# A hybrid decoder trunk in split float32: normed x handed to the matmuls tile by tile at two stage changes, and first chunks multiplied by pieces of their operand

## The edit

At two stage changes (v = 5, layer 0's mixer, and v = 6, layer 1's first projection), VectorE multiplies each tile of x by the norm and the scale in one instruction, ScalarE adds the shift and rounds to xhi in one activation per tile, and VectorE makes xlo from the scaled tile, the shift and xhi. The separate steps (norm over four tiles, scale and shift split over two engines, copy to xhi) go there. The other stages keep their halves. In every first chunk with `ready`, TensorE now takes each piece of xhi against whi and wlo before it waits for the next piece, and the pieces of xlo come behind; before, all of whi came first, one output tile after the other. The semaphores' counts follow. The load of ScalarE's Sqrt table moves ahead of the two Squares of the gated norm.

```diff
-            def against_hi(w, first, last, wait=False):
+            def in_parts():
+                for p, ks in enumerate(x_parts(ready)):
+                    pe.wait_ge(sem["xs_hi"], x_before(ready) + p + 1)
+                    for w in (whi, wlo):
+                        if p == 0 and w is wlo:
+                            pe.wait_ge(sem["lo_ready"], n + 1)
+                        for j, out in enumerate(outs):
+                            for k in range(KT)[ks]:
+                                pe.matmul(out, w[slot][:, k, j * P:(j + 1) * P], hi(k), start=w is whi and k == 0, stop=False)
+                for p, ks in enumerate(x_parts(ready)):
+                    pe.wait_ge(sem["xs_lo"], x_before(ready) + p + 1)
+                    for j, out in enumerate(outs):
+                        for k in range(KT)[ks]:
+                            ins = pe.matmul(out, whi[slot][:, k, j * P:(j + 1) * P], lo(k), start=False, stop=k == KT - 1)
+                return ins
+            def against_hi(w, first, last):
                 for j, out in enumerate(outs):
                     for k in range(nk):
-                        if wait and j == 0 and k % HT == 0:
-                            pe.wait_ge(sem["xs_hi"], 2 * ready - 1 + k // HT)
                         ins = pe.matmul(out, w[slot][:, k, j * P:(j + 1) * P], hi(k), start=first and k == 0,
                                         stop=last and k == nk - 1)
                 return ins
-            def against_lo(last, wait=False):
+            def against_lo(last):
                 for j, out in enumerate(outs):
                     for k in range(nk):
-                        if wait and j == 0 and k % HT == 0:
-                            pe.wait_ge(sem["xs_lo"], 2 * ready - 1 + k // HT)
                         ins = pe.matmul(out, whi[slot][:, k, j * P:(j + 1) * P], lo(k), start=False,
                                         stop=last and k == nk - 1)
                 return ins
-            against_hi(whi, first, False, bool(ready))
-            if not ready:
-                against_lo(False)
+            if ready:
+                if between:
+                    between()
+                in_parts().then_inc(sem["w_used"], 1)
+                return
+            against_hi(whi, first, False)
+            against_lo(False)
             if between:
                 between()
             pe.wait_ge(sem["lo_ready"], n + 1)
-            ins = against_hi(wlo, False, last and not ready)
-            if ready:
-                ins = against_lo(last, True)
-            ins.then_inc(sem["w_used"], 1)
+            against_hi(wlo, False, last).then_inc(sem["w_used"], 1)
...
         PAIRS = [slice(k, k + MT) for k in range(0, KT, MT)]
+        TILES = [slice(k, k + 1) for k in range(KT)]
+        BY_TILE = (5, 6)
+        def scaled_before(m):
+            return (0, 2, 2 + KT, 2 + 2 * KT)[m]
+        def h_before(m):
+            return (0, 2, 3, 4)[m]
+        def acts_before(m):
+            return (0, 2, 2, 2)[m]
+        def x_parts(v):
+            return TILES if v in BY_TILE else HALVES
+        def x_before(v):
+            return sum(len(x_parts(u)) for u in range(1, v))
...
                 sh, sc = mod[:, l, 3 * k * KT:(3 * k + 1) * KT, :], mod[:, l, (3 * k + 1) * KT:(3 * k + 2) * KT, :]
+                if m in (1, 2):
+                    for t in range(KT):
+                        act.wait_ge(sem["samp_scaled"], scaled_before(m) + t + 1)
+                        ins = act.activation(xhi[:, t, 0:S], hf[:, t, 0:S], ACT.Identity, bias=sh[:, t, 0:1])
+                        if t == 0:
+                            act.wait_ge(sem["h_ready"], h_before(m) + 1)
+                            ins = act.activation(xhi[:, :, S:T], hf[:, :, S:T], ACT.Copy)
+                        ins.then_inc(sem["xs_hi"], 1)
+                    return
                 for c, ks in enumerate(HALVES):
-                    act.wait_ge(sem["samp_scaled"], 2 * m + c + 1)
+                    act.wait_ge(sem["samp_scaled"], scaled_before(m) + c + 1)
                     for t in range(KT)[ks][HT // 2:]:
                         ins = act.activation(hf[:, t, 0:S], (hf if m else sq1)[:, t, 0:S], ACT.Identity,
                                              bias=sh[:, t, 0:1], scale=sc[:, t, 0:1])
                     ins.then_inc(sem["h_act"], 1)
-                    act.wait_ge(sem["h_act"], 2 * m + c + 1)
-                    act.wait_ge(sem["h_ready"], 2 * m + c + 1)
+                    act.wait_ge(sem["h_act"], acts_before(m) + c + 1)
+                    act.wait_ge(sem["h_ready"], h_before(m) + c + 1)
                     act.activation(xhi[:, ks, :], hf[:, ks, :], ACT.Copy).then_inc(sem["xs_hi"], 1)
...
+                act.preload_act_table(ACT.Sqrt)
                 for g, ks in enumerate(HALVES):
                     act.wait_ge(sem["samp_done"], G * l + g + 1)
                     act.activation(zs[:, ks, :], hf[:, ks, :], ACT.Square).then_inc(sem["gate_sq"], 1)
-                act.preload_act_table(ACT.Sqrt)
                 for g in range(G):
...
                 for c, ks in enumerate(HALVES):
-                    dve.wait_ge(sem["xs_hi"], 2 * v - 1 + c)
+                    dve.wait_ge(sem["xs_hi"], x_before(v) + c + 1)
                     dve.tensor_tensor(xlo[:, ks, :], src[:, ks, :], xhi[:, ks, :].bitcast(F32), ALU.subtract) \
...
-            def samples_scaled():
+            def modulated_tiles(l, k, v, xv):
                 nonlocal scaled
-                scaled += 1
+                norm_inv(v)
+                sh, sc = mod[:, l, 3 * k * KT:(3 * k + 1) * KT, :], mod[:, l, (3 * k + 1) * KT:(3 * k + 2) * KT, :]
+                hs = hf[:, :, S:T]
+                for t in range(KT):
+                    dve.scalar_tensor_tensor(out=hf[:, t, 0:S], in0=x[:, t, 0:S], scalar=sc[:, t, 0:1],
+                                             in1=rs[:, 0, 0:S], op0=ALU.mult, op1=ALU.mult).then_inc(sem["samp_scaled"], 1)
+                    scaled += 1
+                    if t == 0:
+                        then(dve.tensor_tensor(hs, x[:, :, S:T], bc(rs[:, 0, S:T], 1, [P, KT, B]), ALU.mult))
+                        then(dve.tensor_tensor(hs, hs, sc[:, :, 1:1 + B], ALU.mult))
+                        dve.tensor_tensor(hs, hs, sh[:, :, 1:1 + B], ALU.add).then_inc(sem["h_ready"], 1)
+                samples_scaled(0)
+                dve.wait_ge(sem["h_ready"], h_before(2 * l + k) + 1)
+                for t in range(KT):
+                    dve.wait_ge(sem["xs_hi"], x_before(xv) + t + 1)
+                    if t == 0:
+                        dve.tensor_tensor(xlo[:, :, S:T], hs, xhi[:, :, S:T].bitcast(F32), ALU.subtract)
+                    dve.scalar_tensor_tensor(out=xlo[:, t, 0:S], in0=hf[:, t, 0:S], scalar=sh[:, t, 0:1],
+                                             in1=xhi[:, t, 0:S].bitcast(F32), op0=ALU.add, op1=ALU.subtract) \
+                        .then_inc(sem["xs_lo"], 1)
+            def samples_scaled(more=1):
+                nonlocal scaled
+                scaled += more
                 dve.wait_ge(sem["samp_scaled"], scaled)
...
             for l in range(L):
-                modulated(l, 0, 4 * l + 1, 2 * l + 1)
-                lo_of_x(5 * l + 1, hf)
+                if l:
+                    modulated_tiles(l, 0, 4 * l + 1, 5 * l + 1)
+                else:
+                    modulated(l, 0, 4 * l + 1, 2 * l + 1)
+                    lo_of_x(5 * l + 1, hf)
...
                 dve.wait_ge(sem["x_ready"], 8 * l + 4)
-                modulated(l, 1, 4 * l + 3, 2 * l + 2)
-                lo_of_x(5 * l + 5, hf)
+                if l:
+                    modulated(l, 1, 4 * l + 3, 2 * l + 2)
+                    lo_of_x(5 * l + 5, hf)
+                else:
+                    modulated_tiles(l, 1, 4 * l + 3, 5 * l + 5)
                 dve.wait_ge(sem["st_out"], 16 * (l + 1))
```

More of the change, by code:

```diff
@@ L735, in _ @@
                     pool.memset(facc[:, :, :], 0.0).then_inc(sem["facc_zero"], 1)
-                    pool.wait_ge(sem["h_ready"], 2 * (2 * l + 2))
+                    pool.wait_ge(sem["h_ready"], h_before(2 * l + 1) + 2)
                     pool.wait_ge(sem["st_out"], 16 * (l + 1))
@@ L1088, in _ @@
                     for half, ks in enumerate(HALVES):
-                        pe.wait_ge(sem["xs_hi"], 2 * (5 * l + 5) - 1 + half)
+                        pe.wait_ge(sem["xs_hi"], x_before(5 * l + 5) + half + 1)
                         for c in range(3):
@@ L1117, in _ @@
                     turn_h(2)
-                    pe.wait_ge(sem["xs_lo"], 2 * (5 * l + 5))
+                    pe.wait_ge(sem["xs_lo"], x_before(5 * l + 6))
                     pe.wait_ge(sem["htok_lo"], 3)
```

## What the kernel has to compute

```python
h = rmsnorm(x, W['mix_pre_g'][l]) * (1 + sc1) + sh1
z, xbc, dt_raw, u, v, ga, gb = split_cols(h @ W['w_in'][l], IN_SIZES)
ya, hs, cs = ssd_branch(z, xbc, dt_raw, ...)      # conv, state scan, gated norm
yb, vr = chunk_mlp_branch(jax.nn.gelu(u), jax.nn.gelu(v), ...)
merged = jax.nn.sigmoid(ga) * (ya @ W['w_ssd_out'][l]) + jax.nn.sigmoid(gb) * (yb @ W['w_cmlp_out'][l])
x = x + g1 * rmsnorm(merged @ W['w_o'][l], W['mix_post_g'][l])
h = rmsnorm(x, W['ffn_pre_g'][l]) * (1 + sc2) + sh2
f = swiglu(h, wg, wu, wd) if l % 2 == 0 else moe_swiglu(h, ...)   # 8 experts, top 2
x = x + g2 * rmsnorm(f, W['ffn_post_g'][l])
```

## Where the time went without the edit

| | |
|---|---|
| time, median of 3 runs | 1833.51 us (1833.31 to 1833.87) |
| the profiled execution's own time | 1828.2 us |
| its span | 1826.4 us |
| TensorE (PE) busy | 1730.2 us, 95% |
| VectorE (DVE) busy | 1338.7 us, 73% |
| ScalarE (ACT) busy | 1047.6 us, 57% |
| chain that ended last | PE 83%, DVE 9%, ACT 5%, issue 2%, DMA 1% |
| PE idle before the xhi by whi products of L413 | 33.1 us, of which 21.1 us ended by ACT's xhi of L1313 |

### Profiler output for the unedited kernel

One profiled execution on the slowest core, in us unless ns is written; L12 is line 12 of the kernel. 1 busy time (PEld: TensorE's weight loads), 2 busy tenths in 40 slices (PEclk: granted clock), 3 DMA queues, 4 the chain that ended last, 5 costly groups with the idle time before them and its releaser, 6 DMA issues.

```text
span 1826.4 us, 33624 instructions
## 1 busy us (share of the span) xinstructions
PE 1730.2 (95%) x13288; PEld 1616.7 (89%) x13288; DVE 1338.7 (73%) x1414; ACT 1047.6 (57%) x1107; POOL 66.8 (4%) x110
## 2 busy tenths in 40 slices
PE   6999997999999999998898999999999999999994
PEld 4888997989999899998788989898999999898993
DVE  3867868554444588967657888788887888788984
ACT  2455744443334446655446767677776777677771
POOL 5001100000000001100010000000000000000000
PEclk8999998999999999999988999999999999999996
DMA  9999742468885357753319999999999999999980
GB/s 283 284 289 326 216 138 73 144 194 281 284 276 167 100 162 226 237 163 116 127 47 290 356 346 353 315 327 352 347 346 302 353 347 354 311 340 352 347 291 25
DMA packets 379499, 465.11 MB, mean 255 GB/s; under 512 B 10403, under 2 KB 351603, under 8 KB 379378
## 3 DMA queue, kind: packets, MB, share of 16 engines
q1 hardware_dynamic: 372370, 441.65, 74.0%
q0 software_dynamic: 6720, 20.86, 3.7%
q10 hardware_dynamic: 304, 1.08, 0.2%
HBM read 452.84 MB, written 10.92 MB: 254 GB/s over the span
## 4 chain that ended last, share of the span: by engine, by line
PE 83%; DVE 9%; ACT 5%; issue 2%; DMA 1%; POOL 0%; SPq 0%; DVEq 0%; ACTq 0%; POOLq 0%
PE psum L413 20%; PE psum L422 10%; PE psum L1224 9%; PE psum L1227 9%; PE psum L1222 9%; PE psum L1246 4%; PE psum L1247 4%; PE psum L1250 4%; PE psum L462 2%; PE psum L763 2%; DVE wlo L355 2%; PE psum L1181 1%; PE psum L1198 1%; ACT whi L350 1%; PE psum L1207 1%
## 5 line engine op out<-in xcount | busy, mean ns | idle before, releaser
L377 DVE TENSOR_TENSOR wlo<-raw,whi 128x2048 fp32r<-128x2048 f32 x219 | 501.7, 2292 | 104.9 <-ACT whi L372 104.0
L372 ACT ACTIVATE whi<-raw 128x2048 fp32r<-128x2048 f32 x219 | 418.3, 1911 | 29.2 <-PE psum L1250 28.1
L355 DVE TENSOR_TENSOR wlo<-raw,whi 128x2048 fp32r<-128x2048 f32 x113 | 258.7, 2290 | 182.0 <-ACT whi L350 182.0
L350 ACT ACTIVATE whi<-raw 128x2048 fp32r<-128x2048 f32 x113 | 216.4, 1915 | 86.5 <-PE psum L413 46.5
L413 PE MATMUL psum<-xhi,whi 128*128 128x264 f32 x1584 | 225.9, 296 | 33.1 <-ACT xhi L1313 21.1
L413 PEld LDWEIGHTS psum<-xhi,whi 128*128 128x128 f32 x1584 | 207.0, 194 | 52.5 <-issue 39.5
L413 PE MATMUL psum<-xhi,wlo 128*128 128x264 f32 x1584 | 215.8, 290 | 0.0
L422 PE MATMUL psum<-xlo,whi 128*128 128x264 f32 x1584 | 208.3, 284 | 0.0
L1222 PE MATMUL psum<-whi,hghi 128*128 128x256 f32 x1408 | 202.2, 286 | 3.8 <-issue 3.0
L413 PEld LDWEIGHTS psum<-xhi,wlo 128*128 128x128 f32 x1584 | 203.2, 192 | 0.0
L422 PEld LDWEIGHTS psum<-xlo,whi 128*128 128x128 f32 x1584 | 199.0, 189 | 0.0
(11 more groups left out here) (378 smaller groups left out, 1905.1 us busy)
## 6 DMA issues: line engine op xcount, KB each, us to landing
raw<-in_exp_wd_dram SPq DMA_DIRECT2D x76, 1024.0 KB, 5.1
raw<-in_exp_wg_dram SPq DMA_DIRECT2D x72, 1024.0 KB, 6.6
raw<-in_exp_wu_dram SPq DMA_DIRECT2D x72, 1024.0 KB, 6.8
raw<-in_w_in_dram SPq DMA_DIRECT2D x52, 1024.0 KB, 5.4
raw<-in_w_mod_dram SPq DMA_DIRECT2D x17, 1024.0 KB, 5.5
hf<-in_exp_wu_dram SPq DMA_DIRECT2D x16, 1024.0 KB, 6.7
hf<-in_exp_wg_dram SPq DMA_DIRECT2D x16, 1024.0 KB, 6.9
hf<-in_exp_wd_dram SPq DMA_DIRECT2D x12, 1024.0 KB, 5.3
```

The costliest lines, as they stand in the source:

```text
L350: act.activation(whi[slot], raw[slot], ACT.Copy).then_inc(sem["hi_ready"], 1)
L355: dve.tensor_tensor(wlo[slot], raw[slot], whi[slot].bitcast(F32), ALU.subtract) \
L372: act.activation(whi[j % R3], raw6[slot], ACT.Copy).then_inc(sem["hi_ready"], 1)
L377: dve.tensor_tensor(wlo[j % R3], raw6[slot], whi[j % R3].bitcast(F32), ALU.subtract) \
```

## Expected

TensorE, waiting for xhi, was taken to bound the stage changes. Terms of 7.9 us, about 2.6 us (mixer) and about 2.1 us (layer 1's dt) summed to 12.6 us, taken as 11 us: 1822.5 us, within 1817 to 1829.

## Timing with the edit

Run time went down by 1.1%.

| | before | after |
|---|---|---|
| time, median | 1833.69 us | 1814.74 us (1812.6 to 1815.52) |
| ratio to before | | 0.9891, 95% interval 0.9874 to 0.9908 |
| the profiled execution's own time | 1828.2 us | 1815.52 us |
| its span | 1826.4 us | 1813.7 us |

The kernel is 1.1% faster: 19 us between the two medians, about 20 us by the ratio. The two profiled executions differ by less, 12.7 us of span: the one of before is faster than every timed execution of that kernel in this study, the lowest of which took 1829.11 us.

What follows compares the result with a forecast made beforehand.

Steps and rivals of the forecast that it cites:

- The main cause of the gain: At ssd_out, sixteen products instead of four are ready in TensorE's 2.09 us pause for xhi's second half, so nearly all goes.
- a sum of waits read from one execution: Gains at the first chunks of both layers, read from the profile's rows: 12.6 us in sum, taken as 11 us.
- 1.6 us of loss behind them: Of the 12.6 us sum some is lost where layer 1's VectorE work, not TensorE, leads the chain; 11 us taken.
- dt, halves (layer 0): The first dt chunk, with xhi still in halves: a gain of 0.3 us.
- cmlp_out, each layer: First chunk of cmlp_out: a gain of 0.6 us, twice.
- ssd_out, each layer: First chunk of ssd_out: pause of 2.09 us nearly gone, slow stretch behind it shorter; about 2.3 us, twice, 4.6 us.
- w_o, each layer: First chunk of w_o: a pause of 0.65 us with slow products behind it; a gain of 0.9 us, twice.
- mixer, single tiles (layer 0): Layer 0's mixer: TensorE begins at about 383.0 instead of 384.38 us and the second wait goes; about 2.6 us.
- dt, single tiles (layer 1): Layer 1's dt: VectorE's sixteen narrow instructions set the end, near 639.1 instead of 641.37 us; about 2.1 us.
- The loss that was allowed for VectorE: In layer 1, where VectorE work and not TensorE leads the chain, some of the 12.6 us sum is lost.
- The table load: The earlier table load lies in idle time of ScalarE and gives nothing.
- The feared other side: Thin pieces leave gaps, the clock falls, nine first chunks each lose about 0.5 us net; about 1838 us; slower given 0.03.

## Afterwards

### Why the prediction was wrong

The time was forecast at 1822.5 us within 1817 to 1829, and came out at 1814.74 us.

**The main cause of the gain, as forecast in kind.** The new order in the first chunks gives TensorE work while the second half of xhi is still being made. This alone, with no stage made tile by tile, took the kernel to 0.9892 of its time (0.9875 to 0.9908), 20 us, and the whole change to 0.9891. TensorE's idle time ahead of the first chunks' products fell from 33.1 to 20.8 us with the whole change and to 24.5 us with the new order alone.

**The step that failed: a sum of waits read from one execution, lowered to 11 us, was taken off the median of others, and nothing was put for the time that those lose to the clock.** The traced execution of the kernel before took 1828.2 us, less than any of its timed executions (from 1829.11 us on, median 1833.69 us), while the changed kernel's traced execution, 1815.52 us, lies within its timed ones (1812.6 to 1815.52 us). The forecast missed by 7.8 us: 5.3 us are the distance of the first trace from the median that the 11 us were taken off (1833.51 us), 0.8 us that of the changed kernel's trace from its median, and 1.7 us the rest, 12.7 us between the two traces against 11 us.

What set the first trace apart is the granted clock. It was 0.972 over that execution; over 53 timed executions of the same kernel it lay between 0.962 and 0.969, and the longest (1840.57 us) had 0.962, the shortest (1829.11 us) 0.969. A second trace of the unchanged kernel had a span 10 us longer and a clock of 0.964; layer 1's first w_o chunk took 8.51 us at a clock of 0.80 there, and 6.97 us at 1.00 in the first trace. So the first trace showed fewer dips of the clock than is usual for that kernel, and the prediction took the dips that it did show for small change. The signs lay open: the profiled execution's time was 5 us below the median, and the profile had a chunk with 12 products in 3.0 us beside one with 12 in 1.7 us.

**What a pause costs.** A pause of TensorE cost its own length and, at three of the four w_o chunks in two traces of the kernel before, a stretch at the lower level of 1.2 GHz behind it. With idle products (of a constant, used by nobody) put into the pauses, and no product of the kernel moved, the time fell to 0.9959 (0.9942 to 0.9975), about 7.5 us: so much the clock gave back in that kernel. An estimate from the 53 timed executions comes out near it. There 0.001 of mean clock goes with about 1.4 us, and the changed kernel's four executions ran at 0.972 to 0.974, about 0.006 above the mean of those 53, 0.967: 8 us. By difference the other 12 us or so of the 20 are the pauses turned into work. That is argued and not shown: idle time fell by 12.3 us with the whole change, but only by 8.6 us with the new order alone, which gained the same 20 us. The split is good to about 3 us, by the two intervals; and the filled kernel also swapped twenty of the idle transposes ahead of the stages for ten longer products, so a little of the 7.5 us may be theirs. Nor do all dips stand behind such pauses: of the 10 us between the two traces of the unchanged kernel 3 lie in the first chunks of ssd_out, w_o and layer 1's dt, and 3.1 in two stretches in which TensorE was busy throughout (10.99 us at a clock of 1.00 against 12.55 us at 0.86, and 9.52 us at 1.00 against 11.06 us at 0.85). The Trainium skill, in the page TensorE: Matmul & The Clock Gate, Part 1, tells of one kernel whose number of slow products at its start differs from run to run. The two traces of the unchanged kernel show a like difference in mid-kernel: the same chunk, 6.97 and 8.51 us.

**Terms.** The forecast added up 12.6 us of gains at the first chunks and allowed 1.6 us of loss behind them. Between the first trace and the changed kernel's, TensorE gained 17.9 us at the first chunks and gave 5.2 us back behind them. That the 12.6 us come so close to the 12.7 us between the traces is luck.

| first chunk | forecast, us | layer 0, us | layer 1, us |
|---|---|---|---|
| dt, halves (layer 0) | 0.3 | 1.4 | |
| cmlp_out, each layer | 0.6 | 0.4 | 2.0 |
| ssd_out, each layer | 2.3 | 3.0 | 2.3 |
| w_o, each layer | 0.9 | 2.5 | 0.9 |
| mixer, single tiles (layer 0) | 2.6 | 3.2 | |
| dt, single tiles (layer 1) | 2.1 | | 2.2 |

The terms that fell short most are those where the first trace had the lower clock in the chunk: layer 0's w_o went from 8.53 us at a clock of 0.80 to 6.05 us at 1.00. Layer 1's w_o, already at 1.00 in the first trace (6.97 us), gained the 0.9 us that was forecast; from the second trace (8.51 us) it would have been 2.5 us.

**Single tiles: right in the chunks; at the end they are lost in the noise.** At layer 0's mixer TensorE was forecast to start about 1.4 us sooner and to lose the second wait. It did: its first product came 2.24 us after the end of the norm's reciprocal (at 372.95 us) instead of 3.91 us (380.47 us before), and the chunk ended 8.36 us after it instead of 11.58 us. But with the new order alone it already ended 10.16 us after it (374.59 us there), so the tiles add 1.8 us. Shortly behind it ScalarE waits 2.31 us for a weight chunk to land, and by the next layer's norm 0.8 us of the 1.8 us are left between the two traces. At layer 1's dt, where VectorE was forecast to set the end, the chunk did end 2.2 us sooner behind the reciprocal, but VectorE began its next weight remainder only 0.3 us sooner (7.46 us behind the reciprocal instead of 7.80 us). The loss that was allowed for VectorE is there. Without the new order elsewhere the tiles gave 0.9977 (0.9965 to 0.9990), 4 us, near the forecast 4.7 us; on top of it no gain can be measured (0.9892 and 0.9891, each good to about 3 us), and one of a microsecond or two is not excluded. That the arrival of weights eats it at the mixer is read from one trace and was not tested by itself.

**The table load** was forecast to give nothing, and no gain shows. In layer 0 the wait ahead of ssd_out stayed 4.53 us; in layer 1 it went from 4.74 to 4.53 us, but it was 4.53 us in the second trace of the unchanged kernel too.

**The feared other side**, thin pieces that leave gaps and let the clock fall, did not come: with two products for each piece of xhi at dt, the granted clock was 1.00 over the chunk, against 0.72 and 0.61 in the two traces of the kernel before.

### What to carry to other kernels

Where TensorE waits for an operand that is made in pieces, let every product that a piece allows run before the wait for the next piece; here that alone was worth 1.1%, 20 us, against 8.6 us of idle time removed, in part because the clock stayed up. Before a sum of waits is taken off a median, compare the profiled execution's own time and mean clock with those of the timed ones: if they lie outside, the trace is not the usual case, and a second trace of the same kernel says what varies. Finer pieces pay only as far as the next engine or queue is not what waits: here a chunk that ended 2.2 us sooner left VectorE 0.3 us ahead.

### What was not expected of the hardware

With some hundred more instructions in TensorE's program ahead of the loop over the experts, TensorE waited 3.1 to 3.4 us between weight loads at the loop's two jumps back, against 1.6 to 2.0 us in the two traces of the kernel before, and the clock was 0.66 over the 5 us behind the first of them; each jump then cost 3 us more. This was so in both kernels with that addition. It hid the gain of the filled pauses: 0.9998 with the longer program, 0.9959 with the number of instructions restored, where the two waits were 1.8 and 2.5 us and the clock behind the first was 1.00. That the place of the loop in the program is the reason was not tried by itself.
